# Ends of attention units on VectorE and GpSimd, and the order of banks and transposes at the tail, in an eight-core decoder layer

**Profiler page.** One profiled execution on the slowest core, in us unless ns is written; L12 is line 12 of the kernel. 1 busy time (PEld: TensorE's weight loads), 2 busy tenths in 40 slices (PEclk: granted clock), 3 DMA queues, 4 the chain that ended last, 5 costly groups with the idle time before them and its releaser, 6 DMA issues.

```text
span 1175.8 us, 25362 instructions; the slowest of 8 cores (1171.1 to 1175.8 us)
## 1 busy us (share of the span) xinstructions
PE 1121.5 (95%) x8607; PEld 605.4 (51%) x8607; DVE 652.3 (55%) x1482; ACT 612.1 (52%) x1248; POOL 73.0 (6%) x136
## 2 busy tenths in 40 slices
PE   2998999999999999999999999999999999999997
PEld 1555665676575757644444444444444444444443
DVE  1555767655545455633443476556556564747477
ACT  4755888899999999932222254321111212030354
POOL 1000222222110000000000000000000000000000
PEclk9998999999999999999999999999999999999999
DMA  9963000002011015172041165511111111111034
GB/s 195 205 155 58 5 10 10 6 7 43 11 17 27 3 21 100 29 248 75 1 72 36 41 113 92 115 36 37 37 37 36 36 37 37 37 36 36 1 123 164
DMA packets 36123, 70.04 MB, mean 60 GB/s; under 512 B 21312, under 2 KB 22080, under 8 KB 32032
## 3 DMA queue, kind: packets, MB, share of 16 engines
q0 software_dynamic: 5184, 34.15, 16.5%
q1 hardware_dynamic: 30816, 34.28, 10.1%
HBM read 89.38 MB, written 8.39 MB: 83 GB/s over the span
## 4 chain that ended last, share of the span: by engine, by line
PE 86%; DMA 6%; DVE 3%; issue 2%; ACT 2%; DVEq 0%; POOL 0%; SPq 0%; ACTq 0%; POOLq 0%
PE bank L808 55%; PE bank L959 13%; PE bank L1002 9%; PE bank L979 7%; DMA RG<-x 4%; DMA uT<-RG 1%; PE bank L962 1%; PE bank L1039 1%; ACT RG L1158 1%; DVE RG L1215 1%; DVE RG L1407 0%; ACT RG L1116 0%; DVE RG L1298 0%; PE bank L855 0%; ACT RG L1125 0%
## 5 line engine op out<-in xcount | busy, mean ns | idle before, releaser
L1158 ACT ACTIVATE RG<-bank 128x512 bf16<-128x512 f32 (+1 forms) x752 | 371.6, 629 | 27.3 <-PE bank L962 12.3
L808 PE MATMUL bank<-uT,arena 128*128 128x512 bf16 x1712 | 377.8, 379 | 1.2 <-ACT RG L1193 1.2
L808 PE MATMUL bank<-arena,RG 128*128 128x512 bf16 x1280 | 277.6, 379 | 1.8 <-DVE RG L1392 1.8
L808 PEld LDWEIGHTS bank<-uT,arena 128*128 128x128 bf16 x1712 | 167.2, 98 | 201.8 <-issue 2.1
L959 PE MATMUL bank<-RG 100*128 100x512 bf16 (+6 forms) x816 | 247.8, 339 | 3.0 <-DVE RG L1258 2.0
L1193 ACT ACTIVATE RG<-bank 128x512 f32<-128x512 f32 x128 | 76.3, 597 | 307.3 <-PE bank L808 292.8
L979 PEld LDWEIGHTS bank<-RG 128*128 128x128 bf16 x2864 | 171.3, 97 | 94.6 <-issue 13.5
L979 PE MATMUL bank<-RG 128*128 128x65 bf16 (+1 forms) x2864 | 209.4, 194 | 9.0 <-DVE RG L1363 4.9
L808 PEld LDWEIGHTS bank<-arena,RG 128*128 128x128 bf16 x1280 | 125.3, 98 | 153.0 <-issue 2.3
L1396 DVE TENSOR_TENSOR RG<-RG,bank 128x512 f32<-128x512 f32 x256 | 174.9, 686 | 49.0 <-PE bank L808 48.8
L1434 DVE TENSOR_TENSOR RG<-RG 128x512 bf16<-128x512 f32 x128 | 88.0, 692 | 123.4 <-ACT RG L1193 123.4
(11 more groups left out here) (114 smaller groups left out, 664.6 us busy)
## 6 DMA issues: line engine op xcount, KB each, us to landing
arena<-wall POOLq DMA_DIRECT2D x30, 1024.0 KB, 9.5
RG<-x SPq DMA_DIRECT2D x32, 512.0 KB, 14.2
out<-RG SPq DMA_DIRECT2D x32, 256.0 KB, 2.2
RG<-c_qx SPq DMA_DIRECT2D x8, 144.0 KB
arena<-wall POOLq DMA_DIRECT2D x4, 256.0 KB, 19.4
RG<-wall POOLq DMA_DIRECT2D x1, 1024.0 KB, 12.0
arena<-wall POOLq DMA_DIRECT2D x1, 576.0 KB, 11.2
RG<-c_kx SPq DMA_DIRECT2D x4, 144.0 KB
```

The lines of the kernel that those rows point to most:

```text
L808: i = pe.matmul(out=banks[bank][:, 0:cols], lhsT=lhsT(k), rhs=rhs(k), start=k == 0, stop=k == n - 1)
L1158: act.activation(out=PT[t % NPT][:, 0:d['cols']], in_=banks[t % 4][:, 0:d['cols']], func=AF.Exp).then_inc(exped, 1)
```

**Starting point.**

| | before |
|---|---|
| median of 3 runs | 1178.72 us (1177.71 to 1247.04) |
| profiled execution | time 1177.3 us, span 1175.8 us, cores 1171.1 to 1175.8 us |
| TensorE matmul busy | 1121.5 us, 95% |
| VectorE busy | 652.3 us, 55% |
| ScalarE busy | 612.1 us, 52% |
| GpSimd busy | 73.0 us, 6% |
| chain that ended last | PE 86%, DMA 6%, DVE 3%, ACT 2%, issue 2% |
| TensorE clock granted, mean | 0.994 on the slowest core |

**Task.**

```python
u = rms_norm(h, norm_mix[i])
parts = jnp.split(u @ w_in[i], IN_OFFSETS, axis=-1)   # q_n, kc, vc, ks, vs, kw, vw, gate_n, q_f, k_f, v_f, f_l
gates = jax.nn.sigmoid(gate_n)                        # 3 branches x 8 heads
...
o_cmp = jnp.einsum('bghtn,bgnd->bghtd', p_cmp, vcmp)
imp = jnp.einsum('bghtn,nj->bgtj', p_cmp, overlap)    # summed over the 4 heads of a group
_, sel_idx = lax.top_k(score, n_sel)                  # score from imp
...
o_n = gates[0] * o_cmp + gates[1] * o_sel + gates[2] * o_win
o_f = forgetting_attention(q_f, k_f, v_f, f_logit)
g_a, g_b = jnp.split(jax.nn.sigmoid(u @ w_merge_gate[i] + b_merge_gate[i]), 2, axis=-1)
y = g_a * (o_n @ w_branch_nsa[i]) + g_b * (o_f @ w_branch_fox[i])
h = h + y @ w_out[i]
v = rms_norm(h, norm_mlp[i])
h = h + jnp.square(jax.nn.relu(v @ w_up[i])) @ w_down[i]
return rms_norm(h, norm_final)
```

**Modification.** VectorE's end of a unit becomes a reciprocal of the sums and one multiplication into an SBUF buffer, for the compressed units with the importance columns along (97 columns instead of 64, and later 32); the separate importance step goes. The gates become sigmoids, by two more ScalarE operations in place of VectorE's addition; GpSimd multiplies by the gate, and adds. The buffers between the two go from two to three. At the tail the first eight products take the banks in the order in which the merge lets them go, each waiting for its own; the transposes have six buffers instead of three; the load of UP1 waits for the last transpose, and the load of gfin comes behind all of them.

```diff
@@ -289,12 +289,10 @@
     def cw(g, hl, tg):
         mark.setdefault(('cw', g), len(tiles))
         at_, wl = len(tiles), window_tiles(tg)
-        wb, cb = o_bank(at_, len(wl) + 1), o_bank(at_ + 1, 3)
+        wb, cb = o_bank(at_, len(wl) + 1), o_bank(at_ + 1, 2)
         ct = unit([([(0, 0, 512)], [])], 'cmp', 65 if tg < 2 else 97, cb, g=g, hl=hl, tg=tg)
         wt = unit(wl, 'win', 65, wb, g=g, hl=hl, tg=tg)
         tiles.extend(wt[:1] + ct + wt[1:])
-        if tg >= 2:
-            wt[2]['post'].append(('imp', ct[0]['u']))
         if tg == 1:
             mark['rows', g, hl] = len(tiles)
             tiles[-1]['post'].append(('zero', g, hl))
...
@@ -545,17 +543,13 @@
     lead_banks = [gr['bank'] for gr in agroups if gr['kind'][0] == 'mg']
-    unit_no, imp_no, add_no, cut_no, imp_add_no = {}, {}, {}, {}, {}
+    unit_no, add_no, cut_no = {}, {}, {}
     for kind, *a in steps:
         if kind == 'unit':
             u = units[a[0]]
             unit_no[a[0]] = len(unit_no) + 1
-            if u['kind'] in ('win', 'sel'):
+            if u['kind'] != 'fox':
                 add_no[a[0]] = len(add_no) + 1
-        elif kind == 'imp':
-            imp_no[a[0]] = len(imp_no) + 1
-            if units[a[0]]['hl'] > 0:
-                imp_add_no[a[0]] = len(imp_add_no) + 1
         elif kind == 'exp' and tiles[a[0]]['cuts']:
             cut_no[a[0]] = len(cut_no) + 1
     holder = {}
...
@@ -686,15 +680,9 @@
         mx8 = cv.alloc([8], F32)
         thr = cv.alloc([8, 8], F32)
         rec = [cv.alloc([4], F32) for _ in range(2)]
-        fsc = [cv.alloc([4], F32) for _ in range(2)]
-        tmpos = [cv.alloc([4, 64], F32) for _ in range(2)]
-        tmpi = [cv.alloc([4, 32], F32) for _ in range(2)]
-        w2b = cv.alloc([128], BF16)
-        posb = cv.alloc([64], BF16)
-        cbias = cv.alloc([2], F32)
+        NTMP = 3
+        tmpos = [cv.alloc([4, 97], F32) for _ in range(NTMP)]
         cbias2 = cv.alloc([2], F32)
-        ss = cv.alloc([16, 16], F32)
-        rstd = cv.alloc([16], F32)
         topkV = topkVC[:, 0:256].rearrange('p (a b) -> p a b', a=8)
         topkC = topkVC[:, 256:512].rearrange('p (a b) -> p a b', a=8)
         selbv = selb[:, 64:64 + 512].rearrange('p (g a b) -> p g a b', g=2, a=8)
...
@@ -734,7 +728,8 @@
         vT = uT
         cv3 = Carver(16384)
         gmlp = cv3.alloc([1024], F32)
-        vn = [cv3.alloc([1024], BF16) for _ in range(3)]
+        NVN = 6
+        vn = [cv3.alloc([1024], BF16) for _ in range(NVN)]
         cv4 = Carver(32768 + 65536)
         gfin = cv4.alloc([1024], F32)
         ost = [cv4.alloc([1024], F32) for _ in range(4)]
@@ -747,6 +742,7 @@
         def merge_banks(n):
             return lead_banks + [1, 2] if n == 0 else [3, 4, 5, 0] if n % 2 else [6, 7, 1, 2]
+        tail_banks = merge_banks(30) + merge_banks(31)
         tail = [('out', i, j) for i in range(16) for j in range(2)]
         tail += [('up', 0, tg, c) for tg in range(4) for c in range(4)]
         for fb in range(6):
...
@@ -907,8 +903,6 @@
                     if gr is not None:
                         w.wait_ge(front_by_act, gr['act'])
                         w.wait_ge(front_by_dve, gr['dve'])
-                elif u['before'] in imp_no:
-                    w.wait_ge(imp_out, imp_no[u['before']])
                 else:
                     w.wait_ge(unit_out, unit_no[u['before']])
@@ -1074,10 +1068,14 @@
                 product(bD, 512, 4, lambda k: sbr[:, 4 + k, cb:cb + 128], lambda k: oT[:, 4 + k, token_group(tg)], merge_mm)
             for q, (kind, *a) in enumerate(tail):
-                bank = q % 8
+                bank = tail_banks[q % 8]
                 if q < 8:
-                    w.wait_ge(sig_set, 64)
-                    w.wait_ge(merged, 96)
+
+                    n, s = 30 + q // 4, q % 4
+                    if s < 2:
+                        w.wait_ge(sig_set, 2 * n + s + 1)
+                    else:
+                        w.wait_ge(merged, 3 * n + s - 1)
                 elif q - 8 in resid_no:
                     w.wait_ge(resid, resid_no[q - 8])
                 else:
...
@@ -1086,6 +1084,7 @@
                     i, j = a
                     so = weights('OUT%d' % j, 8)
                     w.wait_ge(*loaded('OUT%d' % j))
+                    w.wait_ge(merged, 3 * (28 + i // 4) + 3)
                     product(bank, 512, 8, lambda k: yT[:, k, token_rows(i)], lambda k: so[:, k, :], tail_mm)
                 elif kind == 'up':
                     fb, tg, c = a
@@ -1146,10 +1145,14 @@
                         c, tg = gr['kind'][1:]
                         act.activation(out=qnA[2 * c][0:64, token_group(tg)], in_=banks[gr['bank']][0:64, :], func=AF.Copy, scale=0.125).then_inc(front_by_act, 1)
             w.wait_ge(front_by_dve, fgroups[fat['tm', 15]]['dve'])
-            act.activation(out=ga, in_=ga, func=AF.Exp, scale=-1.0).then_inc(gate_exp, 1)
+
+            act.activation(out=ga, in_=ga, func=AF.Exp, scale=-1.0)
             step.inc(act.activation(out=spx.rearrange('p (h i) -> p i h', h=8), in_=gates[:, :, 24:32], func=AF.Exp, scale=-1.0))
             step.wait_ge()
             act.activation(out=spx, in_=spx, func=AF.Ln, bias=1.0).then_inc(decay_set, 1)
+            step.inc(act.activation(out=ga, in_=ga, func=AF.Ln, bias=1.0))
+            step.wait_ge()
+            act.activation(out=ga, in_=ga, func=AF.Exp, scale=-1.0).then_inc(gate_set, 1)
             for t in range(NT):
                 d = tiles[t]
...
@@ -1258,55 +1261,29 @@
                     dve.tensor_copy(out=vcmpaug[what[1]][0:127, 0:64], in_=banks[bank][0:127, 0:64]).then_inc(front_by_dve, 1)
                     w.wait_ge(rows_in, 288)
                     dve.memset(ap=vcmpaug[what[1]][0:127, 64:65], constant=1.0).then_inc(vc_one, 1)
-            w.wait_ge(gate_exp, 1)
-            dve.tensor_scalar(out=ga, in0=ga, scalar1=1.0, scalar2=None, op0=ALU.add).then_inc(gate_set, 1)
-
             n_post = 0
-            def reciprocal_of_sums(ob):
-                r = rec[n_post % 2]
-                step.inc(dve.reciprocal(out=r, in_=Obv[ob][:, :, 64]))
+            def unit_end(u):
+
+                ob, tg = u['bank'], u['tg']
+                r, den = rec[n_post % 2], Obv[ob][:, :, 64]
+                w.wait_ge(valued, u['end'])
+                if u['kind'] == 'cmp' and tg == 0:
+                    step.inc(dve.tensor_scalar(out=r, in0=den, scalar1=1e-30, scalar2=None, op0=ALU.max))
+                    step.wait_ge()
+                    step.inc(dve.reciprocal(out=r, in_=r))
+                else:
+                    step.inc(dve.reciprocal(out=r, in_=den))
+                if u['kind'] == 'fox':
+                    nv, c = 64, 512 + (2 * u['p'] + u['a']) * 64
+                    to = otm[:, 4 * tg:4 * tg + 4, c:c + 64]
+                else:
+
+                    nv = 97 if u['kind'] == 'cmp' and tg >= 2 else 64
+                    to = tmpos[add_no[u['u']] % NTMP][:, :, 0:nv]
+                    w.wait_ge(added, add_no[u['u']] - NTMP)
                 step.wait_ge()
-                return r
-
-            def unit_end(u):
-                ob, tg = u['bank'], u['tg']
-                w.wait_ge(valued, u['end'])
-                if u['kind'] == 'fox':
-                    r = reciprocal_of_sums(ob)
-                    c = 512 + (2 * u['p'] + u['a']) * 64
-                    dve.tensor_tensor(out=otm[:, 4 * tg:4 * tg + 4, c:c + 64], in0=Obv[ob][:, :, 0:64], in1=r.unsqueeze(2).to_broadcast([128, 4, 64]), op=ALU.mult).then_inc(unit_out, 1)
-                    return
-                c = u['g'] * 4 + u['hl']
-                fs = fsc[n_post % 2]
-                ginv = gates[:, 4 * tg:4 * tg + 4, {'cmp': 0, 'sel': 8, 'win': 16}[u['kind']] + c]
-                den = Obv[ob][:, :, 64]
-                w.wait_ge(gate_set, 1)
-                if u['kind'] == 'cmp' and tg == 0:
-                    step.inc(dve.scalar_tensor_tensor(out=fs, in0=den, scalar=1e-30, in1=ginv, op0=ALU.max, op1=ALU.mult))
-                else:
-                    step.inc(dve.tensor_tensor(out=fs, in0=den, in1=ginv, op=ALU.mult))
-                step.wait_ge()
-                step.inc(dve.reciprocal(out=fs, in_=fs))
-                step.wait_ge()
-                if u['kind'] == 'cmp':
-                    to = otm[:, 4 * tg:4 * tg + 4, c * 64:(c + 1) * 64]
-                else:
-
-                    to = tmpos[add_no[u['u']] % 2]
-                    w.wait_ge(added, add_no[u['u']] - 2)
-                dve.tensor_tensor(out=to, in0=Obv[ob][:, :, 0:64], in1=fs.unsqueeze(2).to_broadcast([128, 4, 64]), op=ALU.mult).then_inc(unit_out, 1)
-
-            def importance(u):
-                ob, tg, g = u['bank'], u['tg'], u['g']
-                w.wait_ge(valued, u['end'])
-                r = reciprocal_of_sums(ob)
-                if u['hl'] == 0:
-                    to = impacc[:, 4 * tg - 8:4 * tg - 4, g, :]
-                else:
-                    to = tmpi[imp_add_no[u['u']] % 2]
```

(72 more changed lines are left out.)

**Estimate beforehand.** TensorE, busy 95% of the span, was taken to bound the kernel. Gains of 3 + 1.8 + 1.2 less 1 made 5 us, from 1178.7 to about 1174 us, range 1166 to 1181 us.

**After the run.** New time over old: 0.9929, so faster.

| | before | after |
|---|---|---|
| median | 1178.31 us (4 runs) | 1169.25 us (1168.77 to 1170.29, 4 runs) |
| ratio of after to before | | 0.9929, 95% interval 0.9917 to 0.9942 |
| profiled execution | time 1177.3 us, span 1175.8 us | time 1168.77 us, span 1167.2 us |
| mean span of the eight cores | 1173.5 us | 1165.7 us |
| TensorE, VectorE, ScalarE, GpSimd busy | 1121.5, 652.3, 612.1, 73.0 us | 1119.2, 641.9, 612.1, 131.3 us |

The kernel is faster by 0.7% (by 0.6 to 0.8%), 9.1 us of 1178.3, which is within 2%.

A forecast was written before the change was run, and what follows sets the result against it.

The forecast's parts named there:

- 3 in the attention stage: Attention stage: shorter unit ends and a shorter VectorE queue cut TensorE's waits, 3 us gained.
- 3 at the tail: Tail: first output products wait only for their own bank, 1.8 us; the wait at the last transpose goes, 1.2 us.
- 1 taken off for the delays of GpSimd: Attention stage: 1 us lost to GpSimd's delays and two more gate operations on ScalarE; three buffers should hold most bursts.
- 13.8 us of busy time: VectorE's unit ends: one 157 ns operation goes from nearly every compressed, window and selected unit, 13.8 us in all.
- Perhaps a third: Between 60 and 500 us: TensorE's 4.9 us of waits for cuts of masked tiles could shrink by perhaps a third.
- The forecast's picture of the way GpSimd hurts: Unit ends: GpSimd falls behind in bursts, VectorE waits for a free buffer with masks and evictions queued behind it.
- The load: GpSimd from 120 to 180 us: busy time grows from 16.7 to some 42 of 60 us, below its limit.
- 1.8 us for the first output products: Tail: first output products wait for their own bank instead of the last merge, 1.8 us gained.
- Its other term, 1.2 us: Tail: a wait the profile puts down to a relu is the last transpose; six buffers and later load remove 1.2 us.
- weight loads delay the transposes: Tail: weight loads hold up the last transpose, causing the 1.2 us wait.
- The rival: Unit ends: GpSimd bursts stall VectorE, 96 ends cost TensorE 0.3 us each, 1205 us; slower by over 2% has chance 0.04.

**Why the prediction came out as it did.**

The forecast was 1174 us, faster within 2%, by a gain of 5 us: 3 in the attention stage, 3 at the tail, 1 taken off for the delays of GpSimd and for two gate operations on ScalarE. 9.1 us were measured. The direction, the places and the tail's size (2.9 us) were right, and the time lies in the range given, 1166 to 1181 us; the whole gain was forecast at a little over half, and the miss is in the attention stage.

**The main cause, which was under-priced.** The forecast saw that the shorter unit ends take work off VectorE. It put 3 us on the attention stage, 2 with the 1 for GpSimd taken off; there 4.8 us were gained, GpSimd's cost included. The new ends alone did it: with them on the old plan of banks and top-k steps the kernel took 1170.2 us and kept all 4.8 us, while the new plan with the old ends took 1178.8 us, no gain. Within the ends it is above all the operation less in each: with one 157 ns operation put back in 88 ends the kernel took 1178.9 us and lost 8.8 us of the attention stage; with the importance multiplied apart again in 16 ends it lost 2.1 us. The forecast weighed the operation by its 13.8 us of busy time. In the chain of an end it takes more, since the kernel lets the next operation wait for its result: in the 88 ends of the kernel before, the reciprocal starts 0.27 us on average after the start of the product ahead of it. One such end (core 5; start, duration):

```profile
191.35 0.16 DVE L1288 TENSOR_TENSOR RG<-bank,RG 128x4 f32<-128x4 f32 x1
191.61 0.18 DVE L1290 RECIPROCAL RG<-RG 128x4 f32<-128x4 f32 x1
191.89 0.42 DVE L1298 TENSOR_TENSOR RG<-bank,RG 128x256 bf16<-128x256 f32 x1
```

While VectorE has work queued, what stands behind it, cuts included, comes later by that.

**What failed in that step.** "Perhaps a third" of the 4.9 us that TensorE waited for cuts was a guess; the wait fell to 2.8 us, and that for unit ends from 3.8 to 1.6 us, 4.3 us together, where 3 had been forecast. And the sum stopped at the wait. In the kernel before, the longest one (1.8 us near 191 us) was followed on six of eight cores by 3.4 us at 1.2 GHz, which cost about 0.7 us more: over the same 250 matmuls a core without it took 24.4 us and those with it 25.1. The trace of before had it in view: 0.94 granted clock at 180 to 210 us. The changed kernel's TensorE never waits longer than 0.9 us for a cut on its slowest core, and none of its cores shows the stretch.

**GpSimd's price.** One microsecond was taken off for GpSimd and the two gate operations together. With GpSimd's gate multiplications left out (64) or made copies (32) the changed kernel took 1167.7 us and was 1.8 us further ahead at the merge, 6.6 us instead of 4.8; the gate operations on ScalarE were not tried alone. So two terms were too small, with opposite signs: 3 us for the ends, where 6.6 were gained beside the lighter GpSimd, and 1 us for GpSimd, where its multiplications alone cost 1.8. The forecast's picture of the way GpSimd hurts, a queue that holds VectorE up at the buffers, was not it: with two buffers instead of three VectorE waited 4.9 us for GpSimd and the kernel still took 1169.9 us. The load was forecast well, 42 of 60 us against 38.4 measured. What the traces show is that GpSimd's operations lengthen VectorE's cuts. This is how one looks in the kernel before (core 5; start, duration):

```profile
182.54 0.67 POOL L1489 TENSOR_TENSOR RG<-RG 128x256 bf16<-128x256 bf16 x1 [1.39 <-DVE RG L1298]
182.60 0.75 DVE L1363 TENSOR_TENSOR RG<-RG,trib 128x256 bf16<-128x256 bf16 x1
```

The cut starts inside GpSimd's operation and ends at 183.35, 0.14 us after it; the same cut took 0.28 us at 192.57, alone. Over all eight cores of the kernel before, the 128x128 cuts that overlap no GpSimd operation took 218 ns, none over 227, and those that overlap one 457 ns on average; in the changed kernel it is 218 and 421 ns, and twice as many overlap, 256 of 1024 instead of 126. All cuts of a core together ran 4.8 us over their lengths alone in the kernel before, 8.8 us in the changed kernel and 6.1 us in the one with the lighter GpSimd.

The Trainium skill, page "SBUF — State Buffer", section "Who interferes with whom", says that a VectorE instruction with two SBUF inputs contends with a GpSimd instruction that reads SBUF, that the ports they share are an exclusive lock, and that the order of issue decides who blocks. By that rule the cut (both inputs in SBUF) is hit and the unit end (one input in PSUM) is not. The traces agree: the unit ends of 256 columns took 425 ns before and after, those that overlap a GpSimd operation too. The cut above ended 0.14 us behind GpSimd's operation and needs 0.28 us alone, so the trace does not show it held up for the whole of it. That the longer cuts are what makes GpSimd's work cost TensorE 1.8 us is argued from this and not shown by a run of its own.

**The tail.** The forecast had 1.8 us for the first output products, which no longer wait for the last merge; with the tail's part of the change alone the kernel took 1174.7 us and gained 2.0 us there. Its other term, 1.2 us, gained 0.9, and the cure was right, but the reading behind it was not: the forecast took the wait for that of the last transpose, and the profile had named it rightly as one for a relu. In the kernel before (core 5; idle time ahead and its releaser in brackets):

```profile
740.97 1.28 DVE L1407 SCALAR_TENSOR_TENSOR RG<-RG 128x1024 bf16<-128x1024 f32 x1 [10.11 <-DMA uT<-RG]
742.96 1.20 ACT L1193 ACTIVATE RG<-bank 128x512 f32<-128x512 f32 x2 [11.40 <-DVE RG L1434]
743.70 3.61 PE L808 MATMUL bank<-uT,arena 128*128 128x512 bf16 x16 [1.24 <-ACT RG L1193]
```

L1407 fills the buffer of the 16th token tile and waits until the transpose of the 13th has let it go (there are three buffers). VectorE stands there 10.1 us; its squares (L1434) stand behind that, ScalarE's relus behind those, and TensorE, which needs a bank back from a relu, stands 1.2 us. TensorE goes on at 743.70; the last transpose lands only at 745.5, before the product that reads it begins. So the late transposes hold TensorE up through a buffer, not by their own data. The 16 transposes landed in up to 16.6 us in the kernel before and in 4.5 us at most in the changed one:

```profile
DMA to landing us min/median/max: 3.0/3.1/16.6
```

```profile
DMA to landing us min/median/max: 3.0/3.1/4.5
```

Whether the six buffers or the later loads removed the wait was not tried apart. Nor was it that weight loads delay the transposes, as the forecast had it; the trace fits it, with two such loads issued at 724.0 and 725.7 us beside the first late transpose at 724.3.

**The rival** of 1205 us, GpSimd falling behind in bursts and each of 96 ends costing TensorE 0.3 us, did not come: on the slowest core of the changed kernel no unit end waited for GpSimd.

**What to carry to other kernels.**

When an in-order engine serves both the end of units and a step on the bottleneck's path, count the operations in the chain of a unit's end and not only their busy time: one of 157 ns in 88 ends was worth 7 to 9 us here, more than half of its own 13.8 us, though its engine was 55% busy. Read the granted clock next to each wait of the bottleneck: what it loses behind the wait belongs to the wait's price, and cores with and without it give its size. And when work moves to GpSimd, look at which of VectorE's instructions will run beside it, and at their operands, before looking at how full GpSimd gets.

**What the runs showed of the hardware.**

Three things were not expected. A wait of TensorE of 1.8 us between stretches of full work was followed by 3.4 us at 1.2 GHz on six of eight cores, and on two cores not, though they waited as long; it cost about 0.7 us, less than half of the 1.7 us that half the clock for 3.4 us would suggest; in the changed kernel, whose TensorE stands for 1.1 us at most, there was none from 120 to 1150 us. A cut of VectorE (an elementwise minimum of 128x256 bf16 elements, both inputs in SBUF) took 0.28 us alone and 0.75 us when it started 0.06 us into a 0.67 us addition of GpSimd, while multiplications with one input in PSUM took 425 ns beside GpSimd as without it. And the same extra 157 ns in 88 ends cost 8.8 us beside the full work of GpSimd and 7.2 us beside the lighter one, so the two burdens on VectorE more than add up (one profiled execution each; three such executions with the new ends, the changed kernel's and two variants', agree within 0.2 us).
